# Own-token weight units in plain fp32, two K tiles side by side in the array's column halves

## The edit

Units of the own-token kind are no longer split. Their activations are kept as one plain fp32 tensor of 64 columns, and TensorE multiplies the raw unit in plain fp32. Even K tiles (or, for `down`, even output quarters) use columns 0 to 63 of the array and write rows 0 to 63 of the result; odd ones use columns 64 to 127 and write rows 64 to 127. Units of `ki`, `k`, `v` and the convolution stay split as before. The raw ring has nine slots instead of seven, the high parts three buffers instead of four. The tail reads each output quarter from the half it lies in, and the last unit group is laid out by pairs of quarters. The diff, cut to its core:

```diff
-RING_RAW, RING_HI = 7, 4
+RING_RAW, RING_HI = 9, 3
+SPLIT = ("ki", "k", "v", "conv_a", "conv_b")
...
+    split_units = [n for n, x in enumerate(chunk_of) if x[0] in SPLIT]
+    split_no = {n: m for m, n in enumerate(split_units)}
...
-        h_own = sb("h_own", [P, KD, 2 * T], f32r)
+        h_own = sb("h_own", [P, KD, T])
...
+            halves = (slice(0, T), slice(T, P))
...
-                hi, lo = w_hi[:, n % RING_HI, :], w_lo[:, n % RING_RAW, :]
-
-                pe.wait_ge(hi_ready, n + 1)
-                pe.wait_ge(lo_ready, n + 1)
+                raw = w_raw[:, n % RING_RAW, :]
+                if name in SPLIT:
+                    hi, lo = w_hi[:, split_no[n] % RING_HI, :], w_lo[:, n % RING_RAW, :]
+                    pe.wait_ge(hi_ready, split_no[n] + 1)
+                    pe.wait_ge(lo_ready, split_no[n] + 1)
+                else:
+                    pe.wait_ge(raw_full[n % RING_RAW], 16 * (n // RING_RAW + 1))
...
-                            mm(M[c][:], ident[0:T, :], x1[:, quarter(c)], start=True, stop=False)
-                start, stop = u == 0 and name != "last", u == cnt - 1 or name == "last"
+                            mm(M[c][halves[c % 2], :], ident[0:T, 0:T], x1[:, quarter(c)], start=True, stop=False)
+                start, stop = u == 0, u == cnt - 1
...
                     if u == 0:
-                        pe.wait_ge(act_lo, i + 1)
-                    for part in (hi, lo):
-                        for c in range(4):
-                            done = mm(M[c][:], act[:, i % 2, u, :], part[:, quarter(c)], start=False, stop=False)
+                        pe.wait_ge(act_ready, i + 1)
+                    for c in range(4):
+                        done = mm(M[c][halves[c % 2], :], act[:, i % 2, u, :], raw[:, quarter(c)], start=False, stop=False)
+                elif name == "last":
+
+                    pe.wait_ge(act_ready, i + 1)
+                    for kk in range(2):
+                        for c in (u // 2 * 2, u // 2 * 2 + 1):
+                            done = mm(M[c][halves[c % 2], :], act[:, i % 2, u % 2 * 2 + kk, :],
+                                      raw[:, quarter(2 * kk + c % 2)], start=False, stop=u % 2 == 1 and kk == 1)
                 else:
 
-                    own, out = {"co": s_own, "ao": o_own, "out": m_own, "gate": h2_own, "up": h2_own,
-                                "last": act[:, i % 2]}.get(name, h_own), {"gate": S, "up": PT, "last": M[u]}.get(name)
+                    own, out = {"co": s_own, "ao": o_own, "out": m_own, "gate": h2_own, "up": h2_own}.get(name, h_own), \
+                        {"gate": S, "up": PT}.get(name)
                     if out is None:
                         out = M[bank_at[name, i][0]]
                     if name == "qi":
-                        pe.wait_ge(h_own_ready, 2)
+                        pe.wait_ge(h_own_ready, 1)
                     elif name == "co":
-                        pe.wait_ge(s_ready, 1)
+                        pe.wait_ge(s_ready, KC)
                     elif name == "ao":
                         pe.wait_ge(o_ready, PAIRS)
                     elif name == "out" and i == 0:
...
                         pe.wait_ge(m_ready, u + 1)
                     elif name == "gate" and i == 0:
                         pe.wait_ge(h2_ready, u + 1)
-                    elif name == "last":
-                        pe.wait_ge(act_lo, i + 1)
-                    if name == "last":
-                        u = 0
                     for kk in range(KU):
-                        both = own[:, u * KU + kk, :]
-                        mm(out[:], both, hi[:, quarter(kk)], start=start and kk == 0, stop=False)
-                        done = mm(out[:], both, lo[:, quarter(kk)], start=False, stop=stop and kk == KU - 1)
+                        done = mm(out[halves[kk % 2], :], own[:, u * KU + kk, :], raw[:, quarter(kk)],
+                                  start=start and kk < 2, stop=stop and kk >= 2)
                 done.then_inc(units_used, 1)
...
             def high(n):
-                if n >= N:
+                if n not in split_no:
                     return
+                m = split_no[n]
                 sc.wait_ge(raw_full[n % RING_RAW], 16 * (n // RING_RAW + 1))
-                if n >= RING_HI:
-
-                    sc.wait_ge(units_used, n - RING_HI + 1)
-                fn(w_hi[:, n % RING_HI, 0:width(n)], w_raw[:, n % RING_RAW, 0:width(n)], ACT.Copy).then_inc(hi_ready, 1)
+                if m >= RING_HI:
+
+                    sc.wait_ge(units_used, split_units[m - RING_HI] + 1)
+                fn(w_hi[:, m % RING_HI, 0:width(n)], w_raw[:, n % RING_RAW, 0:width(n)], ACT.Copy).then_inc(hi_ready, 1)
...
             def ln_norm(_):
                 sc.wait_ge(s_scaled, 1)
                 for c in range(KC):
-                    fn(acc[:, c, :], acc[:, c, :], ACT.Silu, bias=LN_B[:, c:c + 1], scale=LN_G[:, c:c + 1])\
-                        .then_inc(s_f, 1)
-                sc.wait_ge(s_f, KC)
-                fn(s_own[:, :, 0:T], acc[:], ACT.Copy).then_inc(s_hi, 1)
+                    fn(s_own[:, c, :], acc[:, c, :], ACT.Silu, bias=LN_B[:, c:c + 1], scale=LN_G[:, c:c + 1])\
+                        .then_inc(s_ready, 1)
...
             def y_(c):
 
-                sc.wait_ge(units_used, N - 3 + c)
-                if c >= 2:
-
-                    sc.wait_ge(y_sum, c - 1)
-                fn(lo_half[:, c % 2, :], M[c][T:P, :], ACT.Copy).then_inc(y_lo, 1)
-                for d in [c - 1] * (c > 0) + [c] * (c == 3):
-                    sc.wait_ge(y_sum, d + 1)
-                    if d:
-                        sc.wait_ge(y_squared, d)
-                    fn(junk2[:], x1[:, quarter(d)], ACT.Square, accum_out=ssq[0:T, d:d + 1]).then_inc(y_squared, 1)
+                sc.wait_ge(units_used, N - (0 if c >= 2 else 2))
+                half = slice(c % 2 * T, c % 2 * T + T)
+                if c:
+                    sc.wait_ge(y_squared, c)
+                fn(junk2[:], M[c][half, :], ACT.Square, accum_out=ssq[0:T, c:c + 1]).then_inc(y_squared, 1)
...
             def low(n):
-                if n >= N:
+                if n not in split_no:
                     return
-                dve.wait_ge(hi_ready, n + 1)
+                dve.wait_ge(hi_ready, split_no[n] + 1)
                 w = width(n)
                 v.tensor_tensor(w_lo[:, n % RING_RAW, 0:w], w_raw[:, n % RING_RAW, 0:w],
-                                w_hi[:, n % RING_HI, 0:w].bitcast(f32), ALU.subtract).then_inc(lo_ready, 1)
...
-            v.tensor_copy(h_own[:, :, 0:T], h_hi[:, :, KEYS - T:KEYS].bitcast(f32)).then_inc(h_own_ready, 1)
-            v.tensor_copy(h_own[:, :, T:2 * T], h_lo[:, :, KEYS - T:KEYS].bitcast(f32)).then_inc(h_own_ready, 1)
+            v.tensor_tensor(h_own[:], h_hi[:, :, KEYS - T:KEYS].bitcast(f32), h_lo[:, :, KEYS - T:KEYS].bitcast(f32), ALU.add)\
+                .then_inc(h_own_ready, 1)
...
             def y_(c):
-                dve.wait_ge(y_lo, c + 1)
-                v.tensor_tensor(x1[:, quarter(c)], M[c][0:T, :], lo_half[:, c % 2, :], ALU.add).then_inc(y_sum, 1)
-                dve.wait_ge(y_sum, c + 1)
+                dve.wait_ge(y_squared, c + 1)
                 if c == 0:
                     dve.wait_ge(final_in, 16)
-
-                v.tensor_tensor(h2[:, quarter(c)], x1[:, quarter(c)], g_final[:, quarter(c)], ALU.mult).then_inc(y_by_g, 1)
+                half = slice(c % 2 * T, c % 2 * T + T)
+
+                v.tensor_tensor(h2[:, quarter(c)], M[c][half, :], g_final[:, quarter(c)], ALU.mult).then_inc(y_by_g, 1)
...
             def hidden(j):
                 dve.wait_ge(silu_ready, j + 1)
-                if j:
-                    dve.wait_ge(act_lo, j)
-                v.tensor_tensor(act_f[:], (TS, X)[j % 2][:, KU * T:2 * KU * T].rearrange("p (k t) -> p k t", t=T),
+                if j >= 2:
+
+                    dve.wait_ge(units_used, end["down", j - 2] + 1)
+                v.tensor_tensor(act[:, j % 2], (TS, X)[j % 2][:, KU * T:2 * KU * T].rearrange("p (k t) -> p k t", t=T),
                                 silu_t[:], ALU.mult).then_inc(act_ready, 1)
-                dve.wait_ge(act_hi, j + 1)
-                v.tensor_tensor(act[:, j % 2, :, T:2 * T], act_f[:], act[:, j % 2, :, 0:T].bitcast(f32), ALU.subtract)\
-                    .then_inc(act_lo, 1)
 
...
-    shared["w_down_last"] = columns(w_down[-KU * P:], KU, NU)
+    shared["w_down_last"] = columns(w_down[-KU * P:], 2, 2 * NU)
```

More of the change, by code:

```diff
@@ L280, in in_h @@
             place_h[0] += n
-            assert place_h[0] <= at_h + 8 * KD * KEYS + 8 * KD * T
+            assert place_h[0] <= at_h + 8 * KD * KEYS + 4 * KD * T
             return t
-        m_own = in_h("m_own", [P, KD, 2 * T], f32r)
+        m_own = in_h("m_own", [P, KD, T])
         mc = in_h("mc", [P, KD, T])
@@ L296, in build @@
         tap = sb("tap", [P, 2, KC // 2, T])
-        s_own = sb("s_own", [P, KC, 2 * T], f32r)
```

(64 more changed lines are left out.)

## What the kernel has to compute

```python
h = RMSNorm(x); a, b, q, k, v, qi, ki, wi, ga, gb = split(h @ w_in)
u = a * sigmoid(b)
c = silu(LayerNorm(depthwise_causal_conv(u, width 31))) @ w_conv_out
a = sparse_attend(q, qi, wi, k, v, ki) @ w_attn_out        # top-k keys by the indexer
m = sigmoid(ga) * c + sigmoid(gb) * a
x = x + m @ w_out                                          # D_MODEL 2048
h = RMSNorm(x)
x = x + (silu(h @ w_gate) * (h @ w_up)) @ w_down           # D_FF 5632
y = RMSNorm(x) * g_final
```

## The kernel as it stood

| what | value |
|---|---|
| time, median of 3 runs | 1019.47 us (1016.06 to 1023.76) |
| span of the profiled execution, slowest core | 1011.8 us |
| busy: PE / DVE / ACT / POOL | 815.0 / 739.4 / 615.5 / 152.7 us |
| low parts on DVE (L975), 277 of them | 637.8 us, mean 2321 ns |
| high parts on ACT (L766), 277 of them | 526.2 us, mean 1911 ns |
| PE busy from 200 to 250 and from 250 to 300 us | 50.00 and 50.00 us |
| moved by DMA | 301.04 MB, mean 298 GB/s |
| cores, spans | 996.4 to 1011.8 us |

### One profiled run, no edit

The page is one execution under the profiler, slowest core; times in us unless marked ns, Lnnn a source line. Parts: engine busy times, 40 slices in busy tenths (PEclk is TensorE's granted clock), DMA queues, the critical chain, the costliest instruction groups (busy, mean ns, idle before and its releaser), DMA issues.

```text
span 1011.8 us, 10256 instructions; the slowest of 8 cores (996.4 to 1011.8 us)
## 1 busy us (share of the span) xinstructions
PE 815.0 (81%) x3927; PEld 633.3 (63%) x3927; DVE 739.4 (73%) x546; ACT 615.5 (61%) x478; POOL 152.7 (15%) x132
## 2 busy tenths in 40 slices
PE   4679998999990999999877777977767767768875
PEld 4577676797890879878655665655545545546653
DVE  3476699968760576677778988877777777777777
ACT  5256566655540574666756777666666666666666
POOL 0000001999999000000000000000000000000000
PEclk9989999999995899999999789999999999998898
DMA  9868689988771477989999999999999999999992
GB/s 286 266 202 266 250 295 333 307 282 312 265 281 67 162 268 265 314 307 300 320 318 337 344 339 337 348 339 343 340 336 344 339 345 332 345 341 336 341 359 93
DMA packets 47309, 301.04 MB, mean 298 GB/s; under 512 B 7743, under 2 KB 10175, under 8 KB 11485
## 3 DMA queue, kind: packets, MB, share of 16 engines
q1 hardware_dynamic: 46109, 299.66, 87.6%
q10 hardware_dynamic: 1152, 0.73, 0.3%
HBM read 298.66 MB, written 1.71 MB: 297 GB/s over the span
## 4 chain that ended last, share of the span: by engine, by line
PE 35%; DMA 30%; POOL 15%; DVE 8%; ACT 6%; issue 5%; ACTq 0%; POOLq 0%; SPq 0%; DVEq 0%
DMA w_raw<-in_w_up 10%; POOL tap L501 8%; POOL acc L510 7%; PE M L627 6%; DMA w_raw<-in_w_gate 6%; DMA w_raw<-in_w_down 6%; DVE w_lo L975 6%; PE M L628 6%; ACT w_hi L766 4%; DMA idx_b<-in_idx_ln_b 3%; PE M L603 3%; DMA w_raw<-in_w_o 3%; PE M L594 2%; PE M L596 2%; PE M L595 2%
## 5 line engine op out<-in xcount | busy, mean ns | idle before, releaser
L975 DVE TENSOR_TENSOR w_lo<-w_raw,w_hi 128x2048 fp32r<-128x2048 f32 (+1 forms) x277 | 637.8, 2321 | 104.7 <-ACT w_hi L766 104.0
L766 ACT ACTIVATE w_hi<-w_raw 128x2048 fp32r<-128x2048 f32 (+1 forms) x277 | 526.2, 1911 | 216.8 <-PE M L596 46.6
L501 POOL TENSOR_TENSOR tap<-u_all,conv_w_sb 128x256 f32<-128x256 f32 x62 | 80.0, 1292 | 176.6 <-DVE u_all L1122 171.7
L627 PE MATMUL M<-w_hi,h_own 128*128 128x512 f32 x224 | 93.3, 417 | 15.6 <-issue 14.5
L627 PE MATMUL PT<-w_hi,h_own 128*128 128x512 f32 x176 | 73.5, 418 | 36.2 <-DVE w_lo L975 25.4
L627 PE MATMUL S<-w_hi,h_own 128*128 128x512 f32 x176 | 73.7, 419 | 21.0 <-DVE w_lo L975 18.6
L628 PE MATMUL M<-w_lo,h_own 128*128 128x512 f32 x224 | 90.1, 402 | 0.0
L594 PE MATMUL M<-w_hi,h_hi 128*128 128x512 f32 x192 | 78.0, 406 | 4.9 <-DVE w_lo L975 3.0
L596 PE MATMUL M<-w_hi,h_lo 128*128 128x512 f32 x192 | 76.1, 396 | 0.0
L595 PE MATMUL M<-w_lo,h_hi 128*128 128x512 f32 x192 | 76.0, 396 | 0.0
L510 POOL TENSOR_TENSOR acc<-acc,tap 128x256 f32<-128x256 f32 x60 | 72.9, 1215 | 0.3
(11 more groups left out here) (203 smaller groups left out, 1072.2 us busy)
## 6 DMA issues: line engine op xcount, KB each, us to landing
w_raw<-in_w_gate SPq DMA_DIRECT2D x44, 1024.0 KB, 15.1
w_raw<-in_w_up SPq DMA_DIRECT2D x44, 1024.0 KB, 13.1
w_raw<-in_w_down SPq DMA_DIRECT2D x40, 1024.0 KB, 15.1
w_raw<-in_w_k SPq DMA_DIRECT2D x16, 1024.0 KB, 7.8
w_raw<-in_w_q SPq DMA_DIRECT2D x16, 1024.0 KB, 6.7
w_raw<-in_w_v SPq DMA_DIRECT2D x16, 1024.0 KB, 7.7
w_raw<-in_w_ga SPq DMA_DIRECT2D x16, 1024.0 KB, 6.3
w_raw<-in_w_gb SPq DMA_DIRECT2D x16, 1024.0 KB, 6.9
```

Source lines behind the costliest of these rows:

```text
L501: g.tensor_tensor(tap[:, k % 2], window, along(conv_w[:, four, k:k + 1]), ALU.mult)\
L627: mm(out[:], both, hi[:, quarter(kk)], start=start and kk == 0, stop=False)
L766: fn(w_hi[:, n % RING_HI, 0:width(n)], w_raw[:, n % RING_RAW, 0:width(n)], ACT.Copy).then_inc(hi_ready, 1)
L975: v.tensor_tensor(w_lo[:, n % RING_RAW, 0:w], w_raw[:, n % RING_RAW, 0:w], w_hi[:, n % RING_HI, 0:w].bitcast(f32), ALU.subtract).then_inc( ...
```

## Timing with the edit

New time over old: 0.9644, so faster.

The changed kernel takes 983.53 us, median of 6 runs, where the kernel before takes 1019.01 (6 runs): a ratio of 0.9644, 95% interval 0.9565 to 0.9723, or 35.5 us less.

What follows compares the result with a forecast made beforehand. TensorE was taken as the limit up to about 480 us where not held up, the weight stream in the rest. Gains of 27 + 5 + 6 + 5 = 43 us from 1019 gave 976 us, range 955 to 998.

Steps and rivals of the forecast that it cites:

- The wait for the convolution: At 300 to 330 us the layer norm waits for GpSimd; with fewer low parts the convolution takes about 120 us, saving 27.
- The cost of an unsplit unit: On TensorE, column halves overlap, so four plain fp32 K tiles cost 1.8 to 2.0 us: no change from 1.87.
- The stream: After about 480 us each unit costs 3.1 us at 341 GB/s whatever the split costs: no gain until the end.
- The low-part waits from 100 to 200 us: Waits for low parts between 100 and 200 us were to go, a smaller term of 5 us.
- Two more units in flight: Two more units loaded ahead when the stream becomes the limit, 2 x 3.1 = 6 us gained.
- The tail: At the end, conversion of the last units no longer stands between landing and matmul: about 5 us with what follows.

## Looking back

### Why the prediction was right, and which of its terms were not

The main cause of the 35.5 us is a wait of TensorE, 26.65 us long, for the depthwise convolution on GpSimd. The change removed it by relieving VectorE: with 15 instead of 35 low parts (the subtraction raw minus high, which prepares a split unit) beside it, the convolution took 117 instead of 157 us. Forecast were 976 us and 983.5 were measured.

**The wait for the convolution: right.** TensorE waited 26.65 us before the layer norm, because GpSimd's products and sums took 2.6 to 2.8 us instead of 0.6 to 0.7 while VectorE was subtracting a low part. The price of one subtraction to the convolution can be read from four kernels. Undisturbed, 62 taps at 1.38 us are 86 us; the rest, divided by the number of low parts (or of pairs of filler subtractions of the same total size) made meanwhile:

| kernel | low parts meanwhile | convolution, us | excess for each, us |
|---|---|---|---|
| before | 35 | 157.0 | 2.0 |
| after | 15 | 116.9 | 2.1 |
| after, with filler in this stretch | 16 + 18 pairs | 152.5 | 2.0 |
| before, layer norm 20 units later | 48 | 181.6 | 2.0 |

The forecast had put the new convolution at 120 us; it took 117. Putting the subtractions back as pure filler, which nothing reads, brought a wait of 21.9 us and a ratio of 0.9936 instead of 0.9644; twice the filler outside this stretch left 0.9697. Leaving every unit split and only placing the layer norm 20 units later gave 0.9737, so 0.0263 of the 0.0356 has nothing to do with the matmuls; the same shift in the changed kernel gave nothing (0.9697). The Trainium skill (SBUF — State Buffer, section "SBUF: two separate sides") says that GpSimd and VectorE share one pair of ports, held exclusively for a whole instruction, also by a VectorE operation with two inputs in SBUF. The trace agrees: the long GpSimd operations lie beside such subtractions and are longer by 1.9 to 2.1 us, nearly the length of one, and low parts too are slower beside the convolution (2567 ns on the mean, where 2292 ns is their median over the whole kernel).

**Its size: 23 instead of 27 us, and the difference is the clock.** On the slowest cores the layer norm starts 330.48 - 307.23 = 23.3 us earlier. The convolution is ready at 289.0 us, but TensorE comes only at 307.2, where it had been there at 303.8 before. The cores of one execution of the changed kernel, core 3 and then core 4, tell why (busy time from 200 to 300 us, and the first matmul of the layer norm on core 4):

```profile
200.00:300.00 100.00, 100.00 (x577) 69.81 (x576) 28.37 (x24) 26.27 (x31) 84.53 (x105) 0.94 0.79 266
```

```profile
200.00:300.00 100.00, 100.00 (x617) 72.39 (x614) 28.38 (x24) 26.22 (x30) 82.70 (x102) 1.00 0.94 281
```

```profile
300.34 1.95 PE L688 MATMUL X<-acc,ones 128*128 128x64 f32 x16
```

Cores 4 to 7, at a granted clock of 1.00 in this stretch, reach the layer norm 130.5 us after the start of the convolution, just as long as the kernel before needed up to the beginning of its wait. Cores 0 to 3, at 0.92 to 0.94, take 135 to 137 us, and an unsplit unit takes 2.26 us there in places instead of 1.87. So the unsplit units cost TensorE nothing, and 4.7 us of the slowest core went to its clock. On another chip the changed kernel with seven slots was granted 1.00 there and its slowest core came at 302.1 us. Why these four cores were granted less is open.

**The cost of an unsplit unit: right.** Forecast were 1.8 to 2.0 us for four K tiles in alternating halves, from one pair in the attention scores; measured 1.87 to 1.94 at full clock. With all four tiles in one half a unit by itself took 3.65 us, and the kernel 1050.7 us. So for each K tile the change trades two fp32r matmuls for one plain one of half width at the same price, and TensorE gains nothing. The Trainium skill (TensorE: Matmul & The Clock Gate, section "Part 3: Packing small matmuls — row/col tiling") gives 2.38 times for three 32-column tiles side by side; here two 64-column tiles side by side give 3.65 / 1.94 = 1.9 times.

**The stream: right.** After 500 us VectorE has 375 us less to do and ScalarE 311, and the stream moves 336 to 342 GB/s where it moved 339. What counts is what it had moved when it became the limit, as the first 500 us show, before and then after:

```profile
0.00:500.00 500.00, 434.85 (x2402) 359.02 (x2403) 335.68 (x297) 275.78 (x241) 152.73 (x132) 0.96 0.80 267
```

```profile
0.00:500.00 500.00, 462.49 (x2495) 309.01 (x2495) 181.21 (x224) 153.53 (x174) 112.64 (x132) 0.95 0.89 286
```

19 GB/s more over 500 us are 9.5 MB, and at 341 GB/s 28 us. With the shorter tail that is about the 31.7 us of the span.

**The low-part waits from 100 to 200 us: wrong, 5 us forecast, 1 to 2 found.** The first convolution starts at 172.1 instead of 173.4 us; counted from the use of the indexer's last constant it is 1.0 us less on the slowest cores and 2.0 on the median. The units in that stretch that TensorE waited for are those of the convolution branch, which are still split, and their low parts are still in the chain that ended last.

**Two more units in flight: the 6 us are there, and so is a price at the start that the sum didn't have.** When TensorE takes up the first unit of `co`, the first weight after the part that it bounds, every core has moved 119.4 to 120.0 units with nine slots and 117.5 to 118.0 with seven. That is the lead of two units, 2 x 3.1 us, that was forecast. But a small constant that the layer norm of the indexer's keys waits for lands 31.6 us after its issue with nine slots and 24.7 with seven (medians of the cores; 32.7 in the nine-slot run with filler, on the chip of the seven-slot one), and the convolution starts 7.2 us later. That two more weight loads beside the constant delay it fits, but was not tried alone. On the whole the changed kernel had a ratio of 0.9654 with seven slots and 0.9644 with nine, whose interval is 8 us to either side: no net gain shown. On the slowest cores the constant lands late with seven slots too (32.9 us against 31.9), so the two effects need not cancel exactly.

**The tail: right.** 5 us forecast; with seven slots in both, the time from the last load's issue to the output was 26.3 us with split units and 21.5 without, 4.8 us, and 5 to 6 us if counted from the landing.

So of the 43 us forecast, the main wait and the early waits were to bring 32 and brought 23.3 at the layer norm; 4.7 of the gap is clock, and 3 to 4 are low-part waits that stayed. The ring and the tail were to bring 11. The spans of the two profiles differ by 31.7 us: 23.0 up to the first unit of `co` and 8.7 behind it, where the tail is 5 to 6. The ring's lead should show there too, but with seven slots in both kernels not splitting alone shortened that last part by 7.6 us on the median of the cores (542.3 to 534.7), more than the tail, so what is left isn't isolated. The medians without the profiler differ by 35.5. That the total came within 8 us of the forecast owes something to luck: the clock and the constant's delay were in no term.

### What to carry to other kernels

When two engines hinder each other, the cost shows in the one that has to be waited for, not in the one whose work is removed: compare the shortest and longest instance of one operation on GpSimd and see what VectorE does beside the long ones. Before rebuilding the arithmetic, move the wait: one placement constant gave about three quarters of this gain. A plain fp32 matmul with 64 stationary columns pays only if its neighbour lies in the other column half. And when a ring of weights is made deeper, look at the small constants that load beside it at the start: here one of them landed 7 us later.

### What the runs showed of the hardware

One fp32 subtraction of 128x2048 on VectorE delayed a chain of 128x256 operations on GpSimd by 2.0 us, nearly its whole length of 2.3, in all four kernels, and nearly independently of how densely they came.

Under the saturated stream (341 GB/s) a load took 19.7 us from issue to landing with seven slots and 26.0 with nine, two transfers of 3.1 us more. With seven slots and split units it was 15.1: while a unit spent some 4 us in conversion it held its slot, and the next load was issued that much later.

After 27 us without work TensorE ran the first 16 records of the layer norm in 3.67 us instead of 1.95, at a granted clock of 0.50, a cost of the wait that the idle column doesn't list.
